# Mixer A's part of the sample row: from between the gate groups to around mixer B's near tiles

## The chip, the cores and the metric

The kernel runs on all 8 cores of one Trainium2 chip. Each core runs the same program on its own part of the data, and the cores exchange nothing. The metric is the device time of the slowest core, in microseconds (us); a value is the median of several executions.

## What is computed

One layer of a decoder with two attention mixers side by side, for a prompt of 512 tokens and for 8 samples (one new token each with a past of 512). Cut to what matters here:

```python
h = rmsnorm(x, g_pre)
qa, ka, va, fa, za, qb, kb, vb, zb, ga, gb = jnp.split(h @ w_in, cuts, axis=-1)
# mixer A: forgetting attention, 8 heads of 64, over pages of the cache for the sample
# mixer B: dilated attention, 3 groups of 4 heads, windows (128, 512, 2048), dilations (1, 4, 16)
o_a, o_b, state = attend(...)
u_a = (o_a * silu(za)) @ w_br_a
u_b = (o_b * silu(zb)) @ w_br_b
merged = sigmoid(ga) * u_a + sigmoid(gb) * u_b
x = x + rmsnorm(merged @ w_out, g_post)
x = x + sigmoid(x @ w_ple_gate) * rmsnorm(p_i @ w_ple, g_ple)
# the sample's attention of mixer A (fox_sample), for one new token:
s = einsum("nqhd,nkhd->nhqk", q, k) * 64 ** -0.5 + cT[:, :, P:, None] - cT[:, :, None, :]
o = einsum("nhqk,nkhd->nqhd", softmax(s), v)      # k, v: 512 cached tokens and the new one
```

## The kernel before

Each core holds all 512 prompt tokens' normalised inputs (`h_hi`, `h_lo`), computes the shared keys and values for all of them, and carries 64 prompt tokens and one sample of its own (`OWN` = 66 columns) through the rest. The weights come in 76 tiles of 128 x 1024. Every tile is loaded by SP into `w_raw`, rounded by ScalarE into `w_hi` (`hi_part`, L962), its rest is taken by VectorE into `w_lo` (`lo_part`, L1144), and TensorE takes three products for every product (hi·hi, lo·hi, hi·lo; `product`, L606). Loading, converting and multiplying go round two rings of buffers: `RAW` (5, later 9) and `SPLIT` (4, then 6 from tile 39, then 8 from tile 52, the first tile of `br0`). A conversion waits until TensorE is through with the tile that had the buffer before.

The order of work is one hand-written list, `SCHED` (L75). Each engine walks through it in a program of its own, in order, and waits on semaphores for the others. A step with tiles (`KO`, `KN0`, `G1`, ...) is a projection; the others are pieces of attention. TensorE's small products go to two PSUM banks in turn (`TURNS`): a turn may begin when the turn before the last one has been copied out (`used`, `moved`). ScalarE and VectorE convert ahead of TensorE: by the rule `split_at`, three tiles ahead, later five, then seven; the last four tiles before a long wait (`LONG_WAIT`, tiles 52 to 55, those of the branches) are converted by hand-placed code.

The stretch that matters, in the order of `SCHED`, with TensorE's work:

- **Near tiles**: `KO` (tiles 32 to 35), `KN0`, `KN1` (36, 37), `tKO`, `vtB` (transposes), `VN0`, `VN1` (38, 39). The projections of mixer B.
- `sB0`: scores of mixer B's first pair of heads; `vtN`; `G1` (40 to 43, a gate group); `pB0`: transposed probabilities; `sB1`: scores of the second pair.
- `srow`: the sample's logits as rows on 8 (A) and 4 (B) partitions: transposes of `lg_a` (L913) and `lg_b` (L919), and the new token's own logits by products with `selfq_a` (L921) and `selfq_b` (L923). `G2` (44 to 47) follows; at its first tile `rows_exp` (ScalarE, L1004, L1006) and `rows_normalized` (VectorE, L1322, L1323) make the softmax of both rows.
- `oB0`: outputs of the first pair (L835, L837, L838); `pB1`; `sprob`: the rows' probabilities back onto 128 partitions (A: L929, L934; B: L932, L936); `oB1`; `sval`: the products of the probabilities with the cached values (A: L943, from `kv_past`, 512 columns; B: L948, from `kv_buf`).
- `G3` (48 to 51) with `own_heads` after its first tile (L763, L765: each head's own columns), which gives the turn `ssum`. VectorE's `gated` then makes `oT`, `sig_z`, `og` (L1359) and, once ScalarE has `og_hi`, `og_lo`. Only then may `br0` (52 to 54) and `br1` (55 to 57) begin on TensorE.

On ScalarE, step `sprob` converts the four tiles of `LONG_WAIT`; step `sval` loads the table for Sigmoid and takes it of `zT` (L1113) and of the first three gate groups (L1116). On VectorE, step `sprob` copies the probabilities and then takes `w_lo` of the four tiles; step `sval` selects the heads' columns out of `svalA` and `svalB` (L1475).

Of the kernel before, what the change touches and what calls it, by code (L numbers as in the profile page):

```python
# [88 lines left out]
for _s in SCHED:  # L89
# [3 lines left out]
                   else ["outa", "outb"] if _s == "out1" else ["fin1a", "fin1b"] if _s == "fin1" else [_s] if (TILES_OF[_s] and _s != "out0") or _s[:3] == "gen" else [])  # L93
    TURNS_OF[_s] = {"vtB": ["vtB0", "vtB1"], "pB0": ["pB0", "pB0n"], "pB1": ["pB1", "pB1n"], "qbcB": ["qbcB", "qbcC"],
                    "srow": ["rowA", "rowB"], "sval": ["svalA", "svalB"], "sprob": ["sprob"]}.get(
# [134 lines left out]
def build(nc, A, O):  # L230
    with ExitStack() as ctx:
# [350 lines left out]
        def _(pe):  # L582
# [258 lines left out]
            for s in SCHED:  # L841
# [66 lines left out]
                elif s == "srow":  # L908

                    pe.wait_ge(S["lga"], 1)  # L910
# [3 lines left out]
                    ins.then_inc(S["use"], 1)  # L914
                    pe.wait_ge(S["self_in"], 1)
# [4 lines left out]
                    for k in range(AP_):  # L920
                        mm(b[0:AH, NSLOT:NSLOT + 1], heads_of(k, AH), selfq_a[:, k:k + 1], start=k == 0, stop=k == AP_ - 1)  # L921
                    for k in range(BP):
                        ins = mm(b[0:BH, NSLOT + 2:NSLOT + 2 + BG], heads_of(k, BH), selfq_b[:, k:BG * BP:BP], start=k == 0, stop=k == BP - 1)  # L923
                    ins.then_inc(S["use"], 1)
                elif s == "sprob":
                    pe.wait_ge(S["pns"], 2)
                    b = open_turn("sprob")
                    for k in range(PAGES):
                        nc.tensor.transpose(b[:, k * AH:(k + 1) * AH], row_a[:, k * P:(k + 1) * P], ident[0:AH, 0:AH])  # L929
# [3 lines left out]
                    for k in range(AP_):  # L933
                        mm(b[:, 48 + k:49 + k], sel(k, AH), row_a[:, PAST:PAST + 1], start=True, stop=True)  # L934
                    for k in range(BP):
                        ins = mm(b[:, 52 + k * BG:52 + (k + 1) * BG], sel(k, BH), row_b[:, NSLOT:NSLOT + BG], start=True, stop=True)  # L936
                    ins.then_inc(S["use"], 1)
                elif s == "sval":

                    moved(pe, "sprob")  # L940
                    b = open_turn("svalA")
                    for p in range(PAGES):
                        ins = mm(b[0:AH, 0:AW], prob_s[:, p * AH:(p + 1) * AH], kv_past[:, p, AW:2 * AW], start=p == 0, stop=p == PAGES - 1)  # L943
                    ins.then_inc(S["use"], 1)
# [7 lines left out]
        def _(act):  # L952
# [49 lines left out]
            def rows_exp():  # L1002
                act.wait_ge(S["rowx"], 1)
                af(row_a[:, :], row_a[:, :], ACT.Exp, bias=st_a[:, 0:1], accum_out=st_a[:, 1:2]).then_inc(S["exs"], 1)  # L1004
                act.wait_ge(S["rowx"], 2)
                af(row_b[:, :], row_b[:, :], ACT.Exp, bias=st_b[:, 0:1], accum_out=st_b[:, 1:2]).then_inc(S["exs"], 1)  # L1006
# [28 lines left out]
            for s in SCHED:  # L1035
                for i in range(TILES_OF[s]):
                    for n in split_at(TILE0[s] + i, "ACT"):
                        hi_part(n)
                    if s == "QA" and i == 2:
                        forget_parts()  # L1040
                    if s == "G2" and i == 0:
                        rows_exp()
# [64 lines left out]
                elif s == "sprob":  # L1107
                    for n in LONG_WAIT:
                        hi_part(n)
                elif s == "sval":  # L1110

                    moved(act, "tz")
                    af(sig_z[:, :, :], zT[:, :, :], ACT.Sigmoid).then_inc(S["sigm"], 1)  # L1113
                    for g in ("G0", "G1", "G2"):
# [20 lines left out]
        def _(dve):  # L1135
# [182 lines left out]
            def rows_normalized():  # L1318

                for k, (st, row) in enumerate(((st_a, row_a), (st_b, row_b))):  # L1320
                    dve.wait_ge(S["exs"], k + 1)
                    link(V.reciprocal(st[:, 2:3], st[:, 1:2]))  # L1322
                    V.tensor_scalar(row[:, :], row[:, :], st[:, 2:3], None, ALU.mult).then_inc(S["pns"], 1)  # L1323
# [69 lines left out]
            for s in SCHED:  # L1393
                for i in range(TILES_OF[s]):
                    for n in split_at(TILE0[s] + i, "DVE"):
                        lo_part(n)
                    if s == "QA" and i == 2:
                        forget_log()
                    if s == "G2" and i == 0:
                        rows_normalized()  # L1400
# [50 lines left out]
                elif s == "srow":  # L1451
# [143 lines left out]
```

## Time and profile before

| | us |
|---|---|
| median of 3 runs (250.62 to 251.38) | 250.83 |
| the profiled execution | 250.86 |
| its span, first to last instruction, on the slowest core (core 5) | 249.1 |
| spans of the eight cores | 245.1 to 249.1 |
| TensorE busy | 228.0 (92%) |
| TensorE weight loads | 171.1 (69%) |
| VectorE busy | 165.0 (66%) |
| ScalarE busy | 130.2 (52%) |
| DMA engines, mean throughput | 203 GB/s |

Times in the profile are counted from the span's start. A line number such as L606 is that of the kernel before. The profiled execution took 1.76 us more than its span, and stands within 0.03 us of the median. TensorE runs below its full clock in some stretches: the profile gives the granted clock as a share of 2.4 GHz, and its lower level, 1.2 GHz, is 0.5; a value between means that both occurred in the stretch. Start times of rows on one core can be compared directly, and the start of a row less the start of the one before it is the time that the earlier one kept the engine.

### The profile page before, as it was taken

The page shows a single profiled execution, that of the slowest core. Times are in us where ns is not written, and L with a number is a line of the kernel's source. Part 1 is how long each engine was busy: PE and PEld are TensorE (multiplying, and loading weights), DVE is VectorE, ACT ScalarE, POOL GpSimd, SP SyncE. Part 2 cuts the span into 40 slices and gives each one's busy share as a digit, 9 for nine tenths or more (in the row PEclk, how much of TensorE's full clock was granted, in tenths as well). Part 3 has the DMA queues.
Part 4 walks back from the last instruction along what each step waited for, and adds up shares of the span by engine and source line. Part 5 has one row for each costly group of instructions (what it writes and reads, how often), then busy time and mean ns, then how long its engine had stood idle before and what let it go on. Part 6 is the DMA issues. An engine that isn't in the chain of part 4 may idle for free.

```text
span 249.1 us, 3756 instructions; the slowest of 8 cores (245.1 to 249.1 us)
## 1 busy us (share of the span) xinstructions
PE 228.0 (92%) x1418; PEld 171.1 (69%) x1418; DVE 165.0 (66%) x297; ACT 130.2 (52%) x196; POOL 38.0 (15%) x52
## 2 busy tenths in 40 slices
PE   7697999988999999989999999997999994996994
PEld 5487949945986969676969969964672652553573
DVE  1586997987435714740385868649975499779762
ACT  3768278326325512842371267553974395392821
POOL 2031179200000018494000000000000030000000
PEclk9999999999999999999999999999988999799599
DMA  4997859999903837999989978967557259995001
GB/s 99 293 267 269 238 154 277 178 217 304 323 18 120 251 137 182 285 225 168 184 146 294 330 282 243 313 216 213 208 170 244 95 150 282 353 203 150 0 1 42
DMA packets 17302, 50.60 MB, mean 203 GB/s; under 512 B 4689, under 2 KB 4949, under 8 KB 17140
## 3 DMA queue, kind: packets, MB, share of 16 engines
q1 hardware_dynamic: 14836, 43.12, 59.2%
q0 software_dynamic: 2160, 7.21, 12.6%
q8 instruction: 11, 0.18, 0.3%
q14 instruction: 7, 0.06, 0.1%
q10 hardware_dynamic: 288, 0.04, 0.1%
HBM read 49.38 MB, written 3.32 MB: 212 GB/s over the span
## 4 chain that ended last, share of the span: by engine, by line
PE 56%; DVE 23%; ACT 7%; issue 5%; DMA 4%; SPq 3%; DVEq 0%; ACTq 0%
PE pj L606 41%; DVE w_lo L1144 11%; ACT w_hi L962 4%; DMA xT<-in_xT 4%; SPq L468 3%; PE tr L835 2%; PE tr L943 2%; PE sc L796 1%; PE tr L772 1%; PE sc L795 1%; PE tr L784 1%; DVE probT L1292 1%; PE tr L816 1%; PE tr L619 1%; PE sc L806 1%
## 5 line engine op out<-in xcount | busy, mean ns | idle before, releaser
L1144 DVE TENSOR_TENSOR w_lo<-w_raw,w_hi 128x1024 fp32r<-128x1024 f32 x75 | 89.3, 1220 | 27.0 <-ACT w_hi L962 26.8
L962 ACT ACTIVATE w_hi<-w_raw 128x1024 fp32r<-128x1024 f32 x75 | 76.6, 1051 | 26.3 <-PE pj L606 22.2
L606 PE MATMUL pj<-h_hi,w_hi 128*128 128x258 f32 (+2 forms) x224 | 64.3, 287 | 1.1 <-DVE w_lo L1174 1.1
L606 PE MATMUL pj<-h_hi,w_lo 128*128 128x258 f32 (+2 forms) x224 | 63.1, 282 | 0.0
L606 PE MATMUL pj<-h_lo,w_hi 128*128 128x258 f32 (+2 forms) x224 | 62.8, 281 | 0.0
L606 PEld LDWEIGHTS pj<-h_hi,w_hi 128*128 128x128 f32 x224 | 42.4, 189 | 4.1 <-issue 1.5
L606 PEld LDWEIGHTS pj<-h_lo,w_hi 128*128 128x128 f32 x224 | 42.6, 190 | 0.0
L606 PEld LDWEIGHTS pj<-h_hi,w_lo 128*128 128x128 f32 x224 | 42.5, 190 | 0.0
L606 PE MATMUL pj<-w_hi,h_hi 128*66 128x512 f32 x72 | 28.9, 402 | 1.0 <-DVE w_lo L1144 1.0
L606 PE MATMUL pj<-w_hi,h_lo 128*66 128x512 f32 x72 | 28.3, 394 | 0.0
L606 PE MATMUL pj<-w_lo,h_hi 128*66 128x512 f32 x72 | 28.3, 392 | 0.0
L606 PE MATMUL pj<-w_hi,m_hi 128*66 128x512 f32 (+1 forms) x40 | 15.4, 385 | 2.7 <-DVE st_a L1334 2.2
L1033 ACT ACTIVATE prob<-prob,neg_max 128x512 f32<-128x512 f32 (+1 forms) x6 | 4.7, 778 | 23.9 <-DVE neg_max L1261 15.4
L606 PEld LDWEIGHTS pj<-w_hi,h_hi 128*66 128x66 f32 x72 | 9.8, 136 | 9.6 <-DVE w_lo L1144 2.3
L606 PE MATMUL pj<-w_lo,m_hi 128*66 128x512 f32 (+1 forms) x40 | 15.5, 387 | 0.0
L606 PE MATMUL pj<-w_hi,m_lo 128*66 128x512 f32 (+1 forms) x40 | 15.3, 382 | 0.0
L606 PEld LDWEIGHTS pj<-w_hi,h_lo 128*66 128x66 f32 x72 | 9.8, 136 | 6.8
L606 PEld LDWEIGHTS pj<-w_lo,h_hi 128*66 128x66 f32 x72 | 9.8, 137 | 5.6
L562 POOL DMA_DIRECT2D x_own<-in_xo x1 | 0.6, 598 | 82.5 <-PE pj L606 82.5
L1169 DVE SCALAR_TENSOR_TENSOR h_lo<-xT,g_pre,h_hi 128x514 fp32r<-128x514 f32 x8 | 6.0, 752 | 6.8 <-ACT h_hi L970 6.8
L606 PEld LDWEIGHTS pj<-w_hi,m_hi 128*66 128x66 f32 x40 | 6.0, 150 | 6.0 <-issue 4.5
L1261 DVE CUSTOM_DVE_ANT_0 prob<-mask,sc 128x512 f32<-128x512 f32 x4 | 2.7, 682 | 10.4 <-PE sc L796 10.4
(299 smaller groups left out, 323.1 us busy)
## 6 DMA issues: line engine op xcount, KB each, us to landing
w_raw<-in_w SPq DMA_DIRECT2D x75, 512.0 KB, 7.0
xT<-in_xT SPq DMA_DIRECT2D x8, 257.0 KB, 7.5
out_buf<-in_buf POOLq DMA_DIRECT2D x6, 256.0 KB, 11.8
out_buf<-in_buf POOLq DMA_DIRECT2D x3, 254.0 KB, 12.6
toep<-gen_dram POOLq DMA_DIRECT2D x4, 176.0 KB, 9.1
w_raw<-in_w SPq DMA_DIRECT2D x2, 256.0 KB, 6.9
kv_buf<-in_buf POOLq DMA_DIRECT2D x2, 256.0 KB, 6.7
x_own<-in_xo POOLq DMA_DIRECT2D x1, 264.0 KB, 5.7
```

What stands on the lines that cost most here:

```text
L468: sp.dma_start(xT[:, c, :], A["xT"][:, c, :]).then_inc(s_x[c], 16)
L606: ins = mm(out, lhs[a], rhs[b], start=first and i == 0, stop=last and i == 2)
L619: return mm(out, col.to_broadcast([P, P]), ident, start=True, stop=True)
L772: ins = nc.tensor.transpose(b[:, k * OWN:(k + 1) * OWN], src, ident[0:OWN, 0:OWN])
L784: ins = nc.tensor.transpose(b[:, k * P:(k + 1) * P], v[:, LEAD_IN + k * P:LEAD_IN + (k + 1) * P], ident)
L835: ins = mm(b[:, 0:P], v[:, p, k, :], probT[u % 2][:, k, :], start=k == 0, stop=u < AP_ and k == KB - 1)
L943: ins = mm(b[0:AH, 0:AW], prob_s[:, p * AH:(p + 1) * AH], kv_past[:, p, AW:2 * AW], start=p == 0, stop=p == PAGES - 1)
L962: af(hi_of(n)[:, :], raw(n)[:, :], ACT.Copy).then_inc(S["hi"], 1)
L1033: af(prob[u % 2][:, 0:w], prob[u % 2][:, 0:w], ACT.Exp, bias=nm, scale=-1.0, accum_out=den[:, 0, u % 2:u % 2 + 1]).then_inc(S["ex"], 1)
L1144: V.tensor_tensor(lo_of(n)[:, :], raw(n)[:, :], hi_of(n)[:, :].bitcast(F32), ALU.subtract).then_inc(S["lo_v"], 1)
L1169: V.scalar_tensor_tensor(h_lo[:, c, :], xT[:, c, :], g_pre[:, c:c + 1], h_hi[:, c, :].bitcast(F32), ALU.mult, ALU.subtract).then_inc(S["hl ...
L1261: tt(out=prob[i][:, 0:SEQ], in0=mask[:, :], in1=b[:, :], scale=-1.0, scalar=3e38, op0=ALU.add, op1=ALU.min, accum_out=nm(0)).then_inc(S["m ...
```

## The change

The part of the sample that belongs to mixer A gets steps of its own, ahead of mixer B's. `rowA` (logits and the new token's own logit, the latter in a turn of its own, `rowS`) stands before `KO`; the exponential of row A at the third tile of `KO` on ScalarE and its scaling at the fourth on VectorE; `sprobA` stands between `KN0` and `KN1`; `svalA` between `vtB` and `VN0`. `srow`, `sprob` and `sval` keep mixer B's half. The other part of the edit: of the four tiles of `LONG_WAIT`, the first two are converted in `sprob` as before, the other two in `sval`, on ScalarE behind the table load and the Sigmoid of `zT`, on VectorE behind the selection out of `svalB`.

```diff
          "pA1", "vtA2", "KA3", "gen3", "slots", "oA1", "sA2", "VA3", "qbcA", "zA", "pA2", "vtA3", "tQB", "KB0", "qbcB", "oA2", "sA3", "tz", "VB0", "G0", "pA3",
-         "KB1", "oA3", "later", "VB1", "KO", "KN0", "KN1", "tKO", "vtB", "VN0", "VN1", "sB0", "vtN", "G1", "pB0", "sB1", "srow", "G2", "oB0",
+         "KB1", "oA3", "later", "VB1", "rowA", "KO", "KN0", "sprobA", "KN1", "tKO", "vtB", "svalA", "VN0", "VN1", "sB0", "vtN", "G1", "pB0", "sB1", "srow", "G2", "oB0",
...
-                    "srow": ["rowA", "rowB"], "sval": ["svalA", "svalB"], "sprob": ["sprob"]}.get(
+                    "rowA": ["rowA", "rowS"], "srow": ["rowB"], "sval": ["svalB"], "sprob": ["sprob"]}.get(
...
-                elif s == "srow":
-
-                    pe.wait_ge(S["lga"], 1)
+                elif s == "rowA":
+
+                    moved(pe, "later")
                     b = open_turn("rowA")
                     for k in range(PAGES):
                         ins = nc.tensor.transpose(b[0:AH, k * P:(k + 1) * P], lg_a[:, k, :], ident)
                     ins.then_inc(S["use"], 1)
+                    pe.wait_ge(S["self_a"], 1)
+                    b = open_turn("rowS")
+                    for k in range(AP_):
+                        ins = mm(b[0:AH, 0:1], heads_of(k, AH), selfq_a[:, k:k + 1], start=k == 0, stop=k == AP_ - 1)
+                    ins.then_inc(S["use"], 1)
+                elif s == "srow":
+
+                    pe.wait_ge(S["lga"], 1)
                     pe.wait_ge(S["self_in"], 1)
...
-                    for k in range(AP_):
-                        mm(b[0:AH, NSLOT:NSLOT + 1], heads_of(k, AH), selfq_a[:, k:k + 1], start=k == 0, stop=k == AP_ - 1)
+                    ins.then_inc(S["use"], 1)
+                elif s == "sprobA":
+                    pe.wait_ge(S["pns"], 1)
+                    b = open_turn("sprobA")
+                    for k in range(PAGES):
+                        nc.tensor.transpose(b[:, k * AH:(k + 1) * AH], row_a[:, k * P:(k + 1) * P], ident[0:AH, 0:AH])
+                    for k in range(AP_):
+                        ins = mm(b[:, 48 + k:49 + k], sel(k, AH), row_a[:, PAST:PAST + 1], start=True, stop=True)
                     ins.then_inc(S["use"], 1)
...
                     b = open_turn("sprob")
-                    for k in range(PAGES):
-                        nc.tensor.transpose(b[:, k * AH:(k + 1) * AH], row_a[:, k * P:(k + 1) * P], ident[0:AH, 0:AH])
...
-                    for k in range(AP_):
-                        mm(b[:, 48 + k:49 + k], sel(k, AH), row_a[:, PAST:PAST + 1], start=True, stop=True)
...
-                elif s == "sval":
-
-                    moved(pe, "sprob")
+                elif s == "svalA":
+
+                    moved(pe, "sprobA")
                     b = open_turn("svalA")
                     for p in range(PAGES):
                         ins = mm(b[0:AH, 0:AW], prob_s[:, p * AH:(p + 1) * AH], kv_past[:, p, AW:2 * AW], start=p == 0, stop=p == PAGES - 1)
                     ins.then_inc(S["use"], 1)
+                elif s == "sval":
+
+                    moved(pe, "sprob")
                     b = open_turn("svalB")
                     for g in range(BG):
...
+                    if s == "KO" and i == 2:
+                        row_a_exp()
                     if s == "G2" and i == 0:
-                        rows_exp()
+                        row_b_exp()
...
                 elif s == "sprob":
-                    for n in LONG_WAIT:
+                    for n in LONG_WAIT[:2]:
                         hi_part(n)
                 elif s == "sval":
 
                     moved(act, "tz")
                     af(sig_z[:, :, :], zT[:, :, :], ACT.Sigmoid).then_inc(S["sigm"], 1)
+                    for n in LONG_WAIT[2:]:
+                        hi_part(n)
                     for g in ("G0", "G1", "G2"):
                         emptied(act, g)
                     af(gates[:, 0:3, :], gates[:, 0:3, :], ACT.Sigmoid).then_inc(S["sigm"], 1)
...
+                    if s == "KO" and i == 3:
+                        row_normalized(0)
                     if s == "G2" and i == 0:
-                        rows_normalized()
+                        row_normalized(1)
...
-                elif s == "srow":
+                elif s == "rowA":
                     b = turned(dve, "rowA")
                     used(V.tensor_copy(row_a[:, 0:PAST], b[0:AH, :]), "rowA")
+                    b = turned(dve, "rowS")
+                    used(V.tensor_copy(row_a[:, PAST:PAST + 1], b[0:AH, 0:1]), "rowS")
+                    moved(dve, "rowA")
+                    moved(dve, "rowS")
+                    V.tensor_reduce(st_a[:, 0:1], row_a[:, :], AX.X, ALU.max, negate=True).then_inc(S["rowx"], 1)
+                elif s == "srow":
                     b = turned(dve, "rowB")
                     V.tensor_copy(row_b[:, 0:NSLOT], b[0:BH, 0:NSLOT])
-                    V.tensor_copy(row_a[:, PAST:PAST + 1], b[0:AH, NSLOT:NSLOT + 1])
                     used(V.tensor_tensor(row_b[:, NSLOT:NSLOT + BG], b[0:BH, NSLOT + 2:NSLOT + 2 + BG], self_bias[:, :], ALU.add), "rowB")
-                    moved(dve, "rowA")
                     moved(dve, "rowB")
-                    V.tensor_reduce(st_a[:, 0:1], row_a[:, :], AX.X, ALU.max, negate=True).then_inc(S["rowx"], 1)
                     V.tensor_reduce(st_b[:, 0:1], row_b[:, :], AX.X, ALU.max, negate=True).then_inc(S["rowx"], 1)
+                elif s == "sprobA":
+                    b = turned(dve, "sprobA")
+                    V.tensor_copy(prob_s[:, 0:PAGES * AH], b[:, 0:PAGES * AH])
+                    used(V.tensor_copy(self_s[:, 0:AP_], b[:, 48:48 + AP_]), "sprobA")
...
-                    w = PAGES * AH + 2 * BH
-                    V.tensor_copy(prob_s[:, 0:w], b[:, 0:w])
+                    v, w = PAGES * AH, PAGES * AH + 2 * BH
+                    V.tensor_copy(prob_s[:, v:w], b[:, v:w])
                     V.tensor_copy(prob_s[0:SLOTS[2], w:w + BH], b[0:SLOTS[2], w:w + BH])
-                    used(V.tensor_copy(self_s[:, 0:AP_ + BP * BG], b[:, 48:48 + AP_ + BP * BG]), "sprob")
+                    used(V.tensor_copy(self_s[:, AP_:AP_ + BP * BG], b[:, 52:52 + BP * BG]), "sprob")
                     dve.wait_ge(S["logo"], 16)
-                    for n in LONG_WAIT:
+                    for n in LONG_WAIT[:2]:
                         lo_part(n)
-                elif s == "sval":
-
-                    for turn, row, n, w in (("svalA", row_a, AH, AW), ("svalB", row_b, BH, BO)):
-                        b = turned(dve, turn)
-                        used(V.tensor_tensor(row[:, 0:w], b[0:n, 0:w], const[0:n, C_SEL:C_SEL + w], ALU.mult), turn)
+                elif s in ("svalA", "sval"):
+                    turn, row, n, w = ("svalA", row_a, AH, AW) if s == "svalA" else ("svalB", row_b, BH, BO)
+                    b = turned(dve, turn)
+                    used(V.tensor_tensor(row[:, 0:w], b[0:n, 0:w], const[0:n, C_SEL:C_SEL + w], ALU.mult), turn)
+                    if s == "sval":
+                        for n in LONG_WAIT[2:]:
+                            lo_part(n)
```

`rows_exp` and `rows_normalized` are cut into the part for row A and that for row B; nothing else in them changes. No DMA and no load or store is moved, and SP and GpSimd have the same rows in the same order.

TensorE between the transposes of `vB` (end of `vtB`) and the first tile of `VN0`; `kv_past` holds the cached values, `prob_s` the probabilities, of mixer A here. A piece of the difference:

```order
 L772 MATMUL tr<-const,kvO_tok 128x66 x4
 L784 MATMUL tr<-const,vB 128x128 x8
+L953 MATMUL tr<-kv_past,prob_s 8x512 x4
 L606 MATMUL pj<-h_hi,w_hi_61 128x130
 L606 MATMUL pj<-h_lo,w_hi_61 128x130
```

The four products of the sample with the cached values have come in between; the row here is 512 columns by four, and was behind `oB1` before. The transposes and the small products of row A have likewise come in before `KO` and between `KN0` and `KN1`.

ScalarE from the copies of `oB0`'s outputs to the rounding of `og`, before:

```order
L1101 ACTIVATE oT<-tr 64x64
L1102 ACTIVATE oT<-tr 64x64
L962 ACTIVATE w_hi_94<-w_raw_69 128x1024
L962 ACTIVATE w_hi_95<-w_raw_70 128x1024
L962 ACTIVATE w_hi_82<-w_raw_71 128x1024
L962 ACTIVATE w_hi_62<-w_raw_72 128x1024
L1101 ACTIVATE oT<-tr 64x64
L1102 ACTIVATE oT<-tr 64x64
L1113 ACT_TABLE_LOAD
L1113 ACTIVATE sig_z<-zT 128x396
L1116 ACTIVATE gates<-gates 66x1536
L1047 ACTIVATE og_hi<-og 128x396
```

and now:

```order
L1118 ACTIVATE oT<-tr 64x64
L1119 ACTIVATE oT<-tr 64x64
L975 ACTIVATE w_hi_94<-w_raw_69 128x1024
L975 ACTIVATE w_hi_95<-w_raw_70 128x1024
L1118 ACTIVATE oT<-tr 64x64
L1119 ACTIVATE oT<-tr 64x64
L1130 ACT_TABLE_LOAD
L1130 ACTIVATE sig_z<-zT 128x396
L975 ACTIVATE w_hi_82<-w_raw_71 128x1024
L975 ACTIVATE w_hi_62<-w_raw_72 128x1024
L1135 ACTIVATE gates<-gates 66x1536
L1064 ACTIVATE og_hi<-og 128x396
```

Tiles 54 and 55 (`w_hi_82`, `w_hi_62`) have moved behind the copies of `oB1`, the table load and `sig_z`.

VectorE from the last copy out of turn `sprob` to `oT`, before:

```order
L1467 COPY self_s<-tr 128x10
L1144 TENSOR_TENSOR w_lo_96<-w_raw_69,w_hi_94 128x1024
L1144 TENSOR_TENSOR w_lo_97<-w_raw_70,w_hi_95 128x1024
L1144 TENSOR_TENSOR w_lo_153<-w_raw_71,w_hi_82 128x1024
L1144 TENSOR_TENSOR w_lo_66<-w_raw_72,w_hi_62 128x1024
L1475 TENSOR_TENSOR row_a<-tr,const 8x512
L1475 TENSOR_TENSOR row_b<-tr,const 4x256
L1344 TENSOR_TENSOR self_s<-self_s,v_self 128x4
```

and now:

```order
L1495 COPY self_s<-tr 128x6
L1163 TENSOR_TENSOR w_lo_96<-w_raw_69,w_hi_94 128x1024
L1163 TENSOR_TENSOR w_lo_97<-w_raw_70,w_hi_95 128x1024
L1502 TENSOR_TENSOR row_b<-tr,const 4x256
L1163 TENSOR_TENSOR w_lo_153<-w_raw_71,w_hi_82 128x1024
L1163 TENSOR_TENSOR w_lo_66<-w_raw_72,w_hi_62 128x1024
L1363 TENSOR_TENSOR self_s<-self_s,v_self 128x4
```

The selection for row A has left this place (it stands before `VN0`'s conversions now), and the second pair of tiles stands between the selection for row B and the four short operations ahead of `oT`.

## Rows read from the trace of the kernel before

**Rows 1.** Busy time by stretch, core 5: PE, PEld, DVE, ACT, POOL, granted clock, DMA, GB/s.

```profile
149.60:154.90 5.30, 5.30 (x49) 5.29 (x48) 4.65 (x5) 4.47 (x5) 0.00 (x0) 1.00 0.86 235
...
184.30:192.40 8.10, 8.10 (x28) 2.82 (x27) 5.55 (x8) 4.80 (x7) 0.00 (x0) 0.79 0.63 205
```

**Rows 2.** TensorE's timeline, core 5: start, us, line, tiles, [idle before and its releaser].

```profile
169.75 0.65 PE L816 MATMUL tr<-const,prob 128*128 128x128 f32 x4 [0.86 <-DVE prob L1285]
...
172.71 0.60 PE L913 MATMUL tr<-const,lg_a 128*8 128x128 f32 x4 [0.83 <-DVE probT L1292]
173.14 0.50 PE L919 MATMUL tr<-const,lg_b 128*4 128x128 f32 x3
173.57 0.34 PE L921 MATMUL tr<-selfq_a,const 128*8 128x1 f32 x8
173.77 0.24 PE L923 MATMUL tr<-selfq_b,const 128*4 128x3 f32 x4
...
179.56 1.05 PE L835 MATMUL tr<-probT,vB_tok 128*128 128x128 f32 x8
...
180.90 0.27 PE L816 MATMUL tr<-const,prob 128*128 128x128 f32 x1
```

**Rows 3.** The chain that ended last, core 5, 182.4 to 197 us: start, us, what.

```profile
182.49 0.38 PE tr L929 x4
...
183.01 0.89 PE tr L934 x8
183.91 0.45 PE tr L936 x4
184.35 1.09 PE tr L835 x8
...
186.17 4.89 PE tr L943 x8
191.06 1.38 PE tr L948 x6
...
195.49 0.19 DVE oT L1352 x2
...
196.53 0.58 DVE og L1359
```

**Rows 4.** TensorE's timeline of core 4, products with the cached values.

```profile
184.35 3.60 PE L943 MATMUL tr<-kv_past,prob_s 128*8 128x512 f32 x8
187.79 0.38 PE L948 MATMUL tr<-kv_buf,prob_s 128*4 128x256 f32 x1
```

**Rows 5.** TensorE's timeline of core 0, the outputs of the second pair of heads.

```profile
182.00 2.08 PE L835 MATMUL tr<-probT,vB_tok 128*128 128x128 f32 x8
...
184.86 1.02 PE L943 MATMUL tr<-kv_past,prob_s 128*8 128x512 f32 x1
```

**Rows 6.** ScalarE's timeline, core 5.

```profile
155.82 1.31 ACT L1093 ACTIVATE vB_tok<-tr 128x512 f32<-128x512 f32 x2
...
181.57 3.90 ACT L962 ACTIVATE w_hi<-w_raw 128x1024 fp32r<-128x1024 f32 x4
186.20 0.22 ACT L1101 ACTIVATE oT<-tr 64x64 f32<-64x64 f32 x1 [0.73 <-PE tr L838]
...
186.67 1.28 ACT L1113 ACT_TABLE_LOAD   x1
187.97 0.53 ACT L1113 ACTIVATE sig_z<-zT 128x396 f32<-128x396 f32 x1
```

**Rows 7.** VectorE's timeline, core 5.

```profile
184.65 4.61 DVE L1144 TENSOR_TENSOR w_lo<-w_raw,w_hi 128x1024 fp32r<-128x1024 f32 x4
...
192.82 0.14 DVE L1344 TENSOR_TENSOR self_s<-self_s,v_self 128x4 f32<-128x4 f32 x1
...
193.33 0.16 DVE L1349 TENSOR_REDUCE self_s<-self_v 128x2 f32<-128x6 f32 x1
...
198.65 7.05 DVE L1144 TENSOR_TENSOR w_lo<-w_raw,w_hi 128x1024 fp32r<-128x1024 f32 x6 [0.38 <-ACT w_hi L962]
```

More of the change, by code:

```diff
@@ L1000, in forget_parts, with row_a_exp, row_b_exp @@
                 af(fr[:, :], fa[:, :], ACT.Exp, scale=-1.0).then_inc(S["fl"], 1)
-            def rows_exp():
+            def row_a_exp():
                 act.wait_ge(S["rowx"], 1)
                 af(row_a[:, :], row_a[:, :], ACT.Exp, bias=st_a[:, 0:1], accum_out=st_a[:, 1:2]).then_inc(S["exs"], 1)
+            def row_b_exp():
                 act.wait_ge(S["rowx"], 2)
@@ L1316, in tail_base, with row_normalized @@
                 dve.wait_ge(S["base"], k + 1)
[L1318 to L1323, printed above, removed]
+            def row_normalized(k):
+                st, row = ((st_a, row_a), (st_b, row_b))[k]
+                dve.wait_ge(S["exs"], k + 1)
+                link(V.reciprocal(st[:, 2:3], st[:, 1:2]))
+                V.tensor_scalar(row[:, :], row[:, :], st[:, 2:3], None, ALU.mult).then_inc(S["pns"], 1)
             def low_own(s):
```

## The prediction

> **What bounds the kernel now.** I read the busy time by stretch first, then the chain that ended last, then each engine's timeline around the moved steps.
>
> Through the near tiles TensorE is the bound. From 149.60 to 154.90 it is busy 5.30 of 5.30 us at a granted clock of 1.00, full speed [rows 1]. VectorE and ScalarE are busy too (4.65 and 4.47), but with conversions that run ahead. What is added to TensorE here lengthens this stretch by its own time.
>
> From the scores of mixer B on, waits alternate with work. TensorE stands 0.86 us until the first pair's probabilities are scaled, and 0.83 us until they are copied out of their bank [rows 2]. These waits end a chain that begins with `sB0` itself, so a later `sB0` moves them and does not fill them.
>
> From 182.49 until the sums that release `oT` the chain lies wholly on TensorE [rows 3]: `sprob` to 184.35, `oB1` to 186.17, the products with A's cached values (L943) to 191.06, those with B's to 192.44, then `G3`'s first tile and `own_heads`, whose sums release `oT` at 195.49; `og` starts at 196.53. That is where the change takes work away. The four conversions of `LONG_WAIT` lie beside it: ScalarE has them from 181.57 for 3.90 us [rows 6], VectorE from 184.65 for 4.61 us [rows 7], over before L943 ends. They are hidden now by L943.
>
> Part of this stretch is slow for a reason of its own. From 184.30 to 192.40 the granted clock averages 0.79, a mixture of the two levels [rows 1]. Before it TensorE had stood idle several times and done small products. On this core L943 keeps TensorE 4.89 us, where core 4 gives it 3.44 (from 184.35 to 187.79) [rows 3, 4].
>
> Behind `og`, VectorE converts six tiles without a pause from 198.65 for 7.05 us [rows 7]. So everything behind moves with `og`, and the sum is made for the start of `og`: how much earlier or later than 196.53.
>
> **Added ahead of `sB0`, all on the path.**
> - `rowA`: transposes 0.43 us (172.71 to 173.14) and the new token's products 0.20 (173.57 to 173.77) [rows 2]: 0.63.
> - `sprobA`: L929 0.38 and L934 0.90 (183.01 to 183.91) [rows 3]: 1.28.
> - `svalA`: bounds are 3.44 us at full clock (core 4) [rows 4] and 4.89 (core 5) [rows 3]. I take 3.44, since the clock here is 1.00 and TensorE is dense.
> - A new wait. `svalA` needs the bank that ScalarE empties with the first of its two copies of `vB_tok`, 1.31 us for both [rows 6]. One copy is 0.66 us, of which the second set of transposes covers some 0.3: estimate 0.35, bounds 0 and 0.66. Behind it in TensorE's queue stand `VN0` and everything else.
>
> Sum 5.7 us. VectorE's copies and maximum for row A, ScalarE's exponential and the scaling fall between conversions of `KO`, which run three tiles ahead: I cost them at nothing. Where that cover fails, `sprobA` waits; the nearest row is the 0.86 us wait for scaled probabilities [rows 2]. VectorE's selection out of `svalA` blocks its queue until `svalA` is done; behind it stands tile 43's conversion, which `G1` needs only at its last tile: nothing. No DMA and no load is moved.
>
> **Taken away behind `sB0`** (times as in the trace before, so without the 5.7).
> - `srow` loses 0.63 us, so `G2`, `oB0` and `pB1` come 0.63 earlier. VectorE and ScalarE lose row A's part here too, so the second pair's scaling keeps up. `sprob` starts at 182.49 - 0.63 = 181.86.
> - `sprob` keeps L932 (0.14, from 182.87 to 183.01) and L936 (0.44) [rows 3]: ends at 182.5 with some 0.05 for its start.
> - `oB1` took 1.82 us (184.35 to 186.17) [rows 3]; at full clock the same products of `oB0` took 1.34 (179.56 to 180.90) [rows 2]. It ends at 183.85 at full clock.
> - B's values, 1.38 [rows 3], end at 185.2, where before it was 192.44: 7.2 us earlier. If TensorE alone counted, the change would gain 7.2 - 5.7 = 1.5.
>
> **But it does not**, because of what the second pair of conversions now stands behind. On ScalarE, from the end of `oB1`: 0.50 to the table load (186.17 to 186.67), 1.30 for the load (to 187.97), 0.53 for `sig_z` [rows 3, 6]: 186.2. Then tiles 54 and 55 at 3.90 / 4 = 0.98 each [rows 6]: 187.2 and 188.15. On VectorE a tile takes 4.61 / 4 = 1.15 [rows 7]: 187.2 to 188.35, then to 189.5. Behind that the four short operations, 0.67 (192.82 to 193.49) [rows 7]: 190.15. TensorE's sums have been there since about 188. From `oT` to `og` 1.04 us [rows 3]: `og` starts at 191.2, that is 5.3 us earlier than 196.53.
>
> Net: +5.7 - 5.3 = +0.4. This is with `oB1` at full clock. With its 1.82 us of this trace it is +0.9, as `oB1` stands on the path to ScalarE. I take +0.5, nearer to the first: what low clock remains depends on the core. What is late next is `og_lo`: it ends 1.74 us behind the start of `og` (198.65 less 0.38 idle) [rows 3, 7], at 192.95, and `G3`, begun at 185.2 and some 7 us long with `own_heads`, ends at about 192.2, so `br0` waits some 0.7 us where it now follows at once.
>
> **A rule against the trace.** The table load now stands in the chain. The row shows it taking the engine 1.28 us, and ScalarE went from the last copy to the load and on to the Sigmoid without a further gap (186.67, 187.97) [rows 6]; the sum has 1.30. The Trainium skill, in "ScalarE: Activation LUTs", section "What ACT_TABLE_LOAD costs", says that every switch also costs a drain of about 1380 ns beside the load's 1283. By that rule the sum would be about +1.9 in place of +0.5; the row of this case speaks against the drain.
>
> **The sum against the runs.** The profiled execution took 250.86, its span 249.1 and 1.76 around it, within 0.03 of the median. 250.86 + 0.5 = 251.4 us. A measurement of this kernel can tell about 0.3% (0.75 us) from no change: from 250.1 to 251.6 is "same".
>
> **Rivals.**
> 1. *The gain of TensorE is kept.* If the second pair does not hold `og` back (the table load overlaps, or VectorE gets its tiles earlier), `own_heads` sets `oT` as now: `og` 196.53 - 192.44 = 4.1 us behind the end of B's values, 189.3, which is 7.2 earlier: net -1.5, 249.4 us. For it: conversions are hidden today. Against it: both queues are in order, and the pair's place behind the table load is fixed. Chance 0.13.
> 2. *Slower: the low clock catches `oB1`.* L943 leaves the slow stretch, but `oB1` stays behind the same small products and waits for `probT`, and it now releases ScalarE's chain. On core 0 it took 2.86 us (182.00 to 184.86) [rows 5] against 1.34 [rows 2]: 1.5 more, 252.8 us. It decides if the clock falls before `oB1` on a core as late as core 5; there the window shows the fall from 184.30 on [rows 1]. For it: low clock in this stretch on core 0 and core 5. Against it: core 4 was at full speed and fewer small products are left. Chance 0.18.
> 3. *`sprobA` waits for row A's scaling* (exponential and scaling queued behind conversions): up to 0.86 [rows 2], 252.2 us. Chance 0.05.
> 4. *A drain behind the last copy, ahead of the load or the Sigmoid*, of about a second load's length (1.28) [rows 6]: 252.6 us. Against it: no such gap in the row. The Trainium skill's section named above would have it so. Chance 0.04.
>
> The forecast, +0.2 to +1.1 with its bounds, 251.0 to 252.0, has 0.60.
>
> **How the numbers follow.** Faster is rival 1: 0.13. Of the forecast's 0.60, 0.39 lies under 251.6: same 0.39. The rest, 0.21 of the forecast and rivals 2 to 4, is slower: 0.48. The range goes from 250.3, leaving out rival 1, to 253.0, which takes in rivals 2 to 4: some 0.16 is left out.
>
> **What would show it.** Right: `svalA` 3.4 to 3.6 us in the near stretch at clock 1.00 with a wait of a few tenths ahead; `sB0` 5.5 to 5.9 us later than before; ScalarE's tiles 54 and 55 directly behind `sig_z`, VectorE idle until it has them; `oT` following VectorE's four short operations without a wait for TensorE; TensorE idle before `br0`. Wrong: `sB0` later by under 5 or over 6.5 us; `oT` waiting for TensorE's sums (rival 1); `oB1` over 2 us (rival 2); an idle TensorE before `sprobA` (rival 3).

## The result and the profile after

Slower: the changed kernel took 254.45 us (median), the kernel before 251.23 in the same comparison; the ratio is 1.0106 with a 95% interval from 1.0083 to 1.013, some 2.7 us. The forecast was 251.4, its range ended at 253.0. (A median here is over all executions of a comparison; a ratio leaves out those in which the cores of a die take some per cent longer, which happens with the kernel before too.)

The profiled execution took 254.84 us. Span and granted clock of three cores of the changed kernel:

```profile
core 0: 251.1 us, clock 0.973
...
core 5: 246.1 us, clock 0.979
...
core 7: 253.0 us, clock 0.966
```

Core 7 is the slowest, core 5 the fastest of the eight, 6.9 us ahead of it. I divide each core's span at three points: where `rowA` begins (before the change: where `KO` begins), the start of `sB0`, and the start of `og`. The starts of `sB0` and `og`, before and after, for cores 0 to 7:

```
sB0 before  158.9 159.3 162.3 160.2 160.2 161.7 160.8 160.4
sB0 after   171.3 169.3 171.1 167.1 168.9 165.6 167.7 173.2
og  before  195.4 194.2 197.2 195.1 193.4 196.5 194.0 195.3
og  after   201.0 199.0 200.8 196.7 198.6 195.3 197.3 202.9
```

**From `sB0` to `og`** it is 33.2 to 36.5 us before and 29.7 after, on all eight cores. On core 5, on which the prediction was worked out, 34.9 became 29.7: 5.2 us earlier, where 5.3 was forecast. The loss is ahead of `sB0`. **From `rowA` or `KO` to `sB0`** it was 17.6 us on core 5 before. After, it is 23.7 on core 5 and 24.8 to 28.1 on the others, where 17.6 + 5.7 = 23.3 was forecast.

For the slowest core the terms add up (core 5 before, core 7 after): its way to `KO` +1.1, from there to `sB0` +10.5, to `og` -5.2, behind `og` -2.5 (52.6 to 50.1), together +3.9 us, the difference of the spans (249.1, 253.0). The last term is no effect that I can give to the change: behind `og` the cores took 50.1 to 52.6 us before and 50.0 to 52.0 after. It goes with the clock: cores with one fall to 0.5 between `og` and 242 us (core 2 before; 0, 2 and 7 after) took 50.0 to 50.2 us there, the others, with two, 50.8 to 52.6. That cores 0, 2 and 7 are those that stood low longest in the near stretch may be no accident, but no run tests it.

What differs between core 5 and core 7 stands in the busy time by stretch. The columns are the stretch, its length, busy time of TensorE, its weight loads, VectorE, ScalarE and GpSimd with counts of instructions, then the granted clock, the DMA share and GB/s. Core 7, after:

```profile
146.01:151.56 5.55, 5.55 (x25) 3.34 (x26) 4.76 (x6) 4.03 (x6) 0.00 (x0) 1.00 0.39 103
151.56:154.32 2.76, 2.76 (x26) 2.69 (x25) 2.51 (x4) 2.73 (x5) 0.00 (x0) 1.00 0.74 202
155.73:161.04 5.31, 5.31 (x26) 5.31 (x27) 2.75 (x6) 0.51 (x1) 0.00 (x0) 0.50 1.01 299
161.04:163.21 2.17, 2.17 (x14) 1.79 (x13) 0.60 (x4) 0.94 (x3) 0.00 (x0) 0.50 0.98 395
163.21:167.88 4.67, 4.67 (x9) 0.73 (x9) 0.00 (x0) 1.54 (x2) 0.00 (x0) 0.76 0.14 54
167.88:173.39 5.51, 5.51 (x49) 5.51 (x50) 3.33 (x4) 1.06 (x1) 0.00 (x0) 1.00 0.29 95
```

and core 5, after, over the same work:

```profile
150.00:156.00 6.00, 5.92 (x55) 5.62 (x55) 5.59 (x11) 3.46 (x7) 0.00 (x0) 1.00 0.93 282
156.00:160.30 4.30, 4.23 (x13) 1.12 (x14) 0.23 (x4) 2.05 (x3) 0.00 (x0) 1.00 0.98 324
160.30:165.59 5.29, 5.29 (x48) 5.29 (x49) 3.32 (x4) 1.06 (x1) 0.00 (x0) 1.00 0.34 127
```

Which work stands in these stretches is in the chain of work that ended last, core 7 (start, us, engine, tile, line, count):

```profile
145.29 0.44 PE tr L913 x4
145.73 0.28 PE tr L918 x8
146.01 8.31 PE pj L606 x48
154.32 0.34 PE tr L935 x4
154.66 1.07 PE tr L937 x8
155.73 5.32 PE pj L606 x24
161.04 0.46 PE tr L772 x4
161.50 1.71 PE tr L784 x8
163.21 4.67 PE tr L953 x8
167.88 5.51 PE pj L606 x48
173.39 0.91 PE sc L806 x2
```

L935 and L937 are `sprobA`; the 24 products behind it are `KN1`. They take 5.32 us at 0.50, 0.22 us each; the 48 products of `VN0` and `VN1`, of the same shape, take 5.51 us at 1.00, 0.115 each. TensorE never stops: it is busy 5.31 of 5.31 us, at half clock (0.50 is the lower of its two levels, 1.2 GHz). `svalA` (L953) then takes 4.67 at 0.76. The clock is back at 1.00 before it ends.

Seven of the eight cores have such a fall between 150 and 170 us. It begins 0.9 to 3.3 us behind the start of `sprobA` and lasts 3.5 to 10.4 us. On cores 1, 3, 4 and 6 the clock is back within 0.2 us of the start of `svalA`, on core 3 before it, and `svalA` takes its full-clock time; on cores 0, 2 and 7 it is back 2.3 to 2.7 us behind that start. Before the change no core left 1.00 in this stretch. What it costs is to be read against core 5, whose TensorE did the same at full clock:

```profile
155.00 0.43 PE L772 MATMUL tr<-const,kvO_tok 66*128 66x66 f32 x4
155.27 1.32 PE L784 MATMUL tr<-const,vB 128*128 128x128 f32 x8
156.65 3.59 PE L953 MATMUL tr<-kv_past,prob_s 128*8 128x512 f32 x8
```

On core 7 that is 24 x (0.222 - 0.115) = 2.6 us in `KN1`, 2.17 - 1.59 = 0.6 in the two sets of transposes (161.04 to 163.21, against 155.00 to 156.59), and 4.67 - 3.59 = 1.1 in `svalA`: 4.3 in all, of the 28.1 - 23.7 = 4.4 by which core 7 takes longer. Cores 0 and 2 take 28.1 too; the smallest loss of a core that fell is 1.2.

Behind `sB0` the chain is the one forecast. ScalarE of core 7, after (start, us, engine, line, operation, tiles, shapes, idle time before it and what ended it); `sig_z` and the tiles 54 and 55 behind the table load:

```profile
195.86 0.22 ACT L1119 ACTIVATE oT<-tr 64x64 f32<-64x64 f32 x1
196.10 1.28 ACT L1130 ACT_TABLE_LOAD   x1
197.39 0.54 ACT L1130 ACTIVATE sig_z<-zT 128x396 f32<-128x396 f32 x1
197.83 1.99 ACT L975 ACTIVATE w_hi<-w_raw 128x1024 fp32r<-128x1024 f32 x2
```

VectorE of core 7 in the same stretch:

```profile
197.11 0.41 DVE L1502 TENSOR_TENSOR row_b<-tr,const 4x256 f32<-4x256 f32 x1 [0.45 <-PE tr L961]
198.91 2.36 DVE L1163 TENSOR_TENSOR w_lo<-w_raw,w_hi 128x1024 fp32r<-128x1024 f32 x2 [1.39 <-ACT w_hi L975]
201.19 0.15 DVE L1363 TENSOR_TENSOR self_s<-self_s,v_self 128x4 f32<-128x4 f32 x1
...
201.91 0.24 DVE L1371 TENSOR_TENSOR oT<-tr,self_s 128x6 f32<-128x6 f32 x2
...
202.89 0.57 DVE L1378 TENSOR_TENSOR og<-oT,sig_z 128x396 f32<-128x396 f32 x1
```

VectorE stands 1.39 us until ScalarE has tile 54, `oT` follows the four short operations without a wait, and `br0` waits, on TensorE:

```profile
204.69 0.45 PE L606 MATMUL pj<-w_hi,og_hi 128*66 128x512 f32 x1 [0.35 <-DVE og_lo L1380]
```

### The profile page after: what moved, and what is told of

Same layout as the page of the kernel before. It is cut to its first block, busy times and chain, and to the rows that moved or that the text cites. A ratio compares the mean times of both kernels' runs of the same rounds, so it can differ in the third digit from the quotient of the medians.

```text
span 253.0 us, 3761 instructions; the slowest of 8 cores (246.1 to 253.0 us)
## 1 busy us (share of the span) xinstructions
PE 231.1 (91%) x1418; PEld 174.7 (69%) x1418; DVE 165.6 (65%) x299; ACT 129.6 (51%) x196; POOL 38.0 (15%) x52
## 4 chain that ended last, share of the span: by engine, by line
PE 55%; DVE 24%; ACT 8%; issue 5%; DMA 4%; SPq 2%; DVEq 0%; ACTq 0%
PE pj L606 41%; DVE w_lo L1163 12%; ACT w_hi L975 5%; DMA xT<-in_xT 4%; PE tr L835 2%; PE tr L953 2%; SPq L468 2%; PE sc L796 1%; PE tr L784 1%; PE sc L795 1%; PE tr L619 1%; PE tr L772 1%; PE tr L816 1%; DVE probT L1311 1%; PE sc L806 1%
## 5 line engine op out<-in xcount | busy, mean ns | idle before, releaser
L606 PE MATMUL pj<-h_hi,w_hi 128*128 128x258 f32 (+2 forms) x224 | 66.2, 295 | 0.6 <-DVE w_lo L1193 0.6
L606 PE MATMUL pj<-h_hi,w_lo 128*128 128x258 f32 (+2 forms) x224 | 65.0, 290 | 0.0
L606 PE MATMUL pj<-h_lo,w_hi 128*128 128x258 f32 (+2 forms) x224 | 64.6, 289 | 0.0
L606 PEld LDWEIGHTS pj<-h_hi,w_hi 128*128 128x128 f32 x224 | 44.2, 198 | 4.4 <-issue 2.4
L606 PEld LDWEIGHTS pj<-h_lo,w_hi 128*128 128x128 f32 x224 | 44.4, 198 | 0.0
L606 PEld LDWEIGHTS pj<-h_hi,w_lo 128*128 128x128 f32 x224 | 44.3, 198 | 0.0
L606 PE MATMUL pj<-w_hi,m_hi 128*66 128x512 f32 (+1 forms) x40 | 14.7, 367 | 2.7 <-DVE st_a L1353 2.2
L606 PE MATMUL pj<-w_lo,m_hi 128*66 128x512 f32 (+1 forms) x40 | 14.5, 363 | 0.0
L606 PE MATMUL pj<-w_hi,m_lo 128*66 128x512 f32 (+1 forms) x40 | 14.5, 362 | 0.0
L1280 DVE CUSTOM_DVE_ANT_0 prob<-mask,sc 128x512 f32<-128x512 f32 x4 | 2.7, 683 | 10.4 <-PE sc L796 10.4
```

The costliest lines, as they stand in the source:

```text
L606: ins = mm(out, lhs[a], rhs[b], start=first and i == 0, stop=last and i == 2)
L1280: tt(out=prob[i][:, 0:SEQ], in0=mask[:, :], in1=b[:, :], scale=-1.0, scalar=3e38, op0=ALU.add, op1=ALU.min, accum_out=nm(0)).then_inc(S["m ...
```

## The experiments

My theory after the result, C: a run of very small products on TensorE, with narrow projections (130 columns) on both sides, is followed by half clock, which slows all that stands behind it until wide products come (the last part did not hold, see runs 3 and 4). Rivals: W, the work moved there costs its own time and no more; V, the 512-column products of `svalA` bring the clock down; P, the conversions in two pairs cost the time (theory S in the expectations; their "rival D" is V in run 3, W in run 4, and V again in run 6). Each time stands against that of the kernel before in the same comparison. For the experiments I give the number of cores that fell between 150 and 170 us.

**1. Pairs undone** (the changed kernel; all four conversions of `LONG_WAIT` together again):

```diff
-                    for n in LONG_WAIT[:2]:
+                    for n in LONG_WAIT:
...
-                    for n in LONG_WAIT[2:]:
-                        hi_part(n)
```

> The changed kernel with the four branch tiles converted together in step sprob, as before. Theory S (the second pair stands in the chain behind the table load): og comes closer to the scores of mixer B (first L806) than the 29.7 us of the changed kernel, about 28.9, and the time falls by about 0.8 us. Rival (the pair is hidden behind TensorE's own_heads sums): 29.7 stays and the time is unchanged within 0.3. In either, the near stretch keeps its low clock on most cores, since it lies before this edit.

Measured: 254.8 us (254.04 to 255.59) against 251.9; ratio 1.0115, interval 1.002 to 1.021. From `sB0` to `og` it is 28.8 us on all cores, 0.9 less than in the changed kernel; all 8 cores fell, for 3.5 to 10.4 us. The forecast fall of the time by 0.8 us is not seen, but the interval is almost 5 us wide and could not show it. P fell as the cause of the loss: without the pairs the kernel is still slower than before. What `oT` waits for now is TensorE (core 3: 1.07 us for `own_heads`, which waited 0.78 us for VectorE's selection of row B, now behind four conversions).

**2. The pairs alone** (the kernel before, converted in two pairs):

```diff
-                    for n in LONG_WAIT:
+                    for n in LONG_WAIT[:2]:
...
+                    for n in LONG_WAIT[2:]:
+                        hi_part(n)
```

> The kernel before with the pairing alone. Theory S: VectorE takes the second pair behind row B's selection, 2.3 us in front of the four short operations that had 2.0 us to spare, so oT is 0.3 to 0.6 us late and the time is 0.3 to 0.6 us above before. Rival: no change. No core shows a granted clock below 1.00 in the near stretch (149 to 162 us).

Measured: 252.62 us against 251.9 in the medians; ratio 0.9987, interval 0.9934 to 1.0041. No core fell in the near stretch. On the one core without a fall from 176 to 200 us, `sB0` to `og` is 33.5 us, where before it is 33.2 to 33.3 without one. So the pairs by themselves cost some 0.2 us in the profile, below the forecast 0.3 to 0.6, and nothing that the time can show.

**3. Values back** (the changed kernel with `svalA` behind `oB1` again):

```diff
-"KN0", "sprobA", "KN1", "tKO", "vtB", "svalA", "VN0",
+"KN0", "sprobA", "KN1", "tKO", "vtB", "VN0",
...
-"oB1", "sval",
+"oB1", "svalA", "sval",
```

> The changed kernel with svalA (products with A's cached values) back behind oB1; rowA and sprobA stay early. Theory C (sprobA's small products between KN0 and KN1 bring the clock down): seven or so of eight cores still show a fall within 3.5 us of sprobA, KN1 takes about 5.3 us instead of 2.66 on them. Rival D (the stretch with svalA brings it down): no core falls in the near stretch. Time under C: within 1 us of the changed kernel; under D: about 250 to 251.

Measured: 257.07 us (256.46 to 258.29); ratio 1.0219, interval 1.0125 to 1.0313. No faster than the change, with less work in the near stretch (the two intervals just touch); within 1 us of its 254.45 had been expected. Six cores fell, three of them (0, 1, 3) to beyond 170. Core 3:

```profile
150.00:156.00 6.00, 6.00 (x44) 5.91 (x43) 5.96 (x10) 4.38 (x5) 0.00 (x0) 0.77 0.92 270
156.00:162.00 6.00, 6.00 (x32) 5.96 (x32) 1.22 (x5) 1.41 (x4) 0.00 (x0) 0.50 0.96 287
162.00:168.00 6.00, 6.00 (x30) 6.00 (x30) 1.82 (x3) 2.13 (x3) 0.00 (x0) 0.50 0.40 145
168.00:174.00 6.00, 6.00 (x27) 4.97 (x26) 1.64 (x3) 0.00 (x0) 0.00 (x0) 0.53 0.25 90
```

V fell: without `svalA` the clock falls all the same. On cores 0, 1 and 3 it stays low through `VN0` and `VN1` and is back 2.3 to 2.7 us behind the start of `sB0`, whose first products are 512 columns wide. On cores 2, 4 and 6 it is back after 3.5 to 6.9 us, at 159.1 to 160.5, with `sB0` still some 5 us away: wide products are not needed for it.

**4. Added small products** (the kernel before; `sprobA`'s four transposes and four one-column products on constants, between `KN0` and `KN1`):

```diff
+                        for k in range(PAGES):
+                            nc.tensor.transpose(b[:, k * AH:(k + 1) * AH], const[0:AH, C_SEL + k * P:C_SEL + (k + 1) * P], ident[0:AH, 0:AH])
+                        for k in range(AP_):
+                            mm(b[:, 48 + k:49 + k], sel(k, AH), const[0:AH, C_SEL + k:C_SEL + k + 1], start=True, stop=True)
```

> The kernel before with a copy of sprobA's eight instructions (four 8 x 8 transposes, four one-column products, on constants, result overwritten) between KN0 and KN1 and nothing else; it adds work whose result nobody reads. Theory C: most cores show a granted clock of 0.5 for several us from within 3.5 us of them on, and the time rises by 1.3 us for the instructions and up to 3 more for the clock: 252.5 to 255. Rival D: the clock stays 1.00, time +1.3: 252.3 or less.

Measured: 261.36 us (259.55 to 262.77) against 251.9; ratio 1.0353, interval 1.0249 to 1.0457: +8.9 us by the ratio for 1.28 us of instructions, well above the 252.5 to 255 that C had forecast. All eight cores fell, `sB0` began at 162.6 to 171.6. The two latest stood low for 20.5 us. Core 2, one of them:

```profile
156.00:162.00 6.00, 6.00 (x32) 5.96 (x32) 0.60 (x4) 2.28 (x5) 0.00 (x0) 0.50 0.93 290
162.00:168.00 6.00, 6.00 (x30) 6.00 (x30) 2.69 (x3) 1.26 (x2) 0.00 (x0) 0.50 0.27 91
```

The other six were back after 3.5 to 6.9 us, before any product of 512 columns. Core 6, whose `VN0` began at 157.21 and `sB0` at 163.14:

```profile
155.00:158.30 3.30, 3.30 (x20) 3.25 (x19) 0.69 (x5) 1.64 (x5) 0.00 (x0) 0.50 0.96 283
158.50:163.00 4.50, 4.50 (x43) 4.50 (x42) 2.70 (x3) 1.70 (x2) 0.00 (x0) 1.00 0.79 257
```

W fell: nothing of the change is in this kernel except these eight instructions.

**5. Values in the waits** (the changed kernel; `sprobA` between the first two tiles of `G1`, `svalA` in two halves, into a bank of the projections, where TensorE stood idle ahead of `pB0` and of `srow`; row A's selection follows on VectorE in `sprob`, and ScalarE has its four conversions together, VectorE its in pairs):

```diff
-"KN0", "sprobA", "KN1", "tKO", "vtB", "svalA", "VN0", "VN1", "sB0", "vtN", "G1", "pB0", "sB1", "srow",
+"KN0", "KN1", "tKO", "vtB", "VN0", "VN1", "sB0", "vtN", "sprobA", "G1", "svA0", "pB0", "sB1", "svalA", "srow",
...
+JOBS_OF["svA0"], TURNS_OF["svA0"], TURNS_OF["svalA"] = ["svalA"], [], []
```

> The changed kernel with row A's small products (sprobA) between the first two tiles of G1 instead of between KN0 and KN1, the products with A's cached values in two halves in TensorE's two waits (before pB0 and before srow), the selection for row A while VectorE waits for sprob, and of LONG_WAIT all four tiles rounded by ScalarE in sprob, VectorE's part still in two pairs. Theory C (only small products among the narrow projections bring the clock down): near stretch at 1.00 on all cores, the first pB0 about 2.7 us later than before and oB1 about 0.3 to 1 later, og 1 to 2.8 us earlier than before: 248.5 to 250 us, ratio 0.99 to 1.00. Rival (any small products in mid-stream bring it down): low clock inside G1 and after on most cores, 252 us or more.

Measured: 248.43 us in the profiled execution, the lowest of four (up to 262.31), with no interval; run 10 repeats it. The clock is 1.00 on all eight cores from 140 to 170 and on to about 208 us, `sB0` to `og` 31.4 us. TensorE of core 4 (the projections' rows between them left out):

```profile
166.62 0.41 PE L764 MATMUL tr<-const,row_a 8*128 8x8 f32 x4
166.90 1.03 PE L766 MATMUL tr<-row_a,const 8*128 8x1 f32 x8
...
172.15 1.88 PE L962 MATMUL pj<-kv_past,prob_s 128*8 128x512 f32 x4
...
176.02 1.89 PE L956 MATMUL pj<-kv_past,prob_s 128*8 128x512 f32 x4
```

The same small products (L764, L766), now between 512-column tiles, bring no fall. The two halves, 1.9 us each, stand where TensorE waited 0.86 and 0.83 us [rows 2]; by that some 1.7 of their 3.8 us costs nothing (worked out, not measured alone).

**6. Added wide products** (the kernel before; four fp32 products of 512 columns between `vtB` and `VN0`, where `svalA` stands in the change):

```diff
+                            for p in range(PAGES):
+                                mm(b[0:AH, 0:AW], ident[:, p * AH:(p + 1) * AH], kv_past[:, p, AW:2 * AW], start=p == 0, stop=p == PAGES - 1)
```

> The kernel before with a copy of svalA's four products of 512 columns (result overwritten) between vtB and VN0; it adds work whose result nobody reads. Theory C: clock 1.00 in the near stretch on all cores, sB0 3.5 us later, time +3.5. Rival D: several cores fall to 0.5 behind it, more than +3.5.

Measured: 256.59 us in the profiled execution, the lower of two. Runs 6, 7 and 8 stand in one comparison that gives no interval, so I read them by the clock and not by the time. No core fell; core 4, from the added products on:

```profile
158.00:163.00 5.00, 5.00 (x22) 1.96 (x20) 1.71 (x5) 1.64 (x3) 0.00 (x0) 1.00 0.97 287
163.00:168.00 5.00, 5.00 (x41) 4.53 (x40) 1.81 (x3) 1.06 (x1) 0.00 (x0) 1.00 0.68 226
```

They cost their own 3.6 us of TensorE (158.15 to 161.7) and no clock: V fell here too.

**7. Only the one-column products** (run 4 without the transposes; 1.11 us):

```diff
+                        for k in range(AP_):
+                            mm(b[:, 48 + k:49 + k], sel(k, AH), const[0:AH, C_SEL + k:C_SEL + k + 1], start=True, stop=True)
```

> The kernel before with the four one-column products alone (no transposes) between KN0 and KN1, on constants, result overwritten. If they are what brings the clock down, most cores fall within 3.5 us as in dummy_probs; if it takes the whole of the small products, few or none do. Own time 0.9 us.

Measured: 262.94 us in the profiled execution, the lowest of four. Seven cores fell; only core 7 did not. Core 5 (its added products begin at 152.04):

```profile
152.00:156.00 4.00, 4.00 (x24) 3.94 (x22) 4.00 (x5) 2.00 (x3) 0.00 (x0) 0.61 1.04 303
156.00:162.00 6.00, 6.00 (x32) 5.96 (x32) 0.62 (x5) 2.27 (x5) 0.00 (x0) 0.50 0.92 289
162.00:170.00 8.00, 8.00 (x40) 8.00 (x39) 2.75 (x3) 1.27 (x2) 0.00 (x0) 0.50 0.42 114
```

Four products of one column are enough.

**8. As much time in dense products** (six products of 512 columns, 1.5 us, in the same place as in runs 4 and 7):

```diff
+                        for c in range(6):
+                            mm(b[0:OWN, :], h_hi[:, c, 0:OWN], h_hi[:, c, LEAD_IN:NT], start=c == 0, stop=c == 5)
```

> The kernel before with six dense products of 512 columns (1.4 us, result overwritten) in the same place between KN0 and KN1. Theory C: no core falls in the near stretch, time +1.4. Rival (any insertion there that delays the near tiles lets the clock fall): falls as with the small products.

Measured: 255.16 us in the profiled execution, the lowest of three; no core fell. Core 5:

```profile
152.00:156.00 4.00, 4.00 (x32) 3.49 (x32) 3.76 (x5) 3.05 (x4) 0.00 (x0) 1.00 0.95 206
156.00:163.00 7.00, 6.92 (x65) 6.71 (x64) 3.69 (x8) 3.54 (x6) 0.00 (x0) 1.00 0.95 337
```

An interruption of the projections of the same length, in the same place, does nothing to the clock if its products are wide. It is what the added products are that counts. The one-column products also use 8 of 128 partitions, those here all 128; the runs do not separate the two.

**9. `sprobA` in the gate group** (run 3 with one move more: `sprobA` between the first two tiles of `G1`):

```diff
-"KN0", "sprobA", "KN1",
+"KN0", "KN1",
...
+                    if s == "G1" and i == 1:
+                        probs_a()
```

> values_back with one thing changed: sprobA stands between the first two tiles of G1 instead of between KN0 and KN1. Theory C (the place among the narrow projections is what matters): no core falls in the near stretch, sB0 0.6 to 1 us later than before, time 3 us or more below values_back, 250 to 253. Rival (the small products bring the clock down wherever they stand): falls within G1 on most cores and a time as of values_back.

Measured: 248.31 us against 251.68; ratio 0.9871, interval 0.9811 to 0.9931. No core fell, `sB0` at 160.2 to 163.0, `sB0` to `og` 31.6 to 31.7, spans 244.3 to 246.5. Core 3, the slowest:

```profile
149.00:155.00 6.00, 6.00 (x52) 5.61 (x49) 5.53 (x7) 5.68 (x8) 0.00 (x0) 1.00 0.91 253
155.00:162.00 7.00, 6.92 (x65) 6.71 (x64) 4.93 (x10) 3.54 (x6) 0.00 (x0) 1.00 0.93 281
...
180.00:192.00 12.00, 11.49 (x64) 6.27 (x62) 8.27 (x15) 8.10 (x12) 0.00 (x0) 1.00 0.64 210
```

Against run 3 only the place of eight small instructions differs, and the ratio goes from 1.0219 to 0.9871, further down than the 250 to 253 us expected.

**10. Run 5 again, timed:**

> The same kernel as values_in_waits, to be timed in undisturbed executions. Theory C: clock 1.00 from 140 to 170 us on all cores again, og 31.3 us behind sB0, ratio to the kernel before 0.985 to 0.992. Rival (that its one clean profile was luck with the clock): ratio 0.995 or more.

Measured: 248.67 us against 251.68; ratio 0.9844, interval 0.9801 to 0.9887. No core fell from 140 to 170. This and run 9 are faster than both kernels; between the two the intervals do not decide.

## Why the prediction was wrong

**The step that failed** is the one that took the clock as given: "I take 3.44, since the clock here is 1.00 and TensorE is dense". The rows showed the clock of the kernel without `sprobA` in that place. `sprobA` itself changed it, and the sum had no term for what stood behind it: `KN1`, `tKO`, `vtB` and `svalA` wholly or in part at half clock, 1.2 to 4.5 us on seven of eight cores, 4.4 on the slowest, which sets the time. Runs 4 and 7 (small products alone: eight and seven cores), 6 and 8 (wide ones: none) and the pair 3 and 9 show it. The upper bound, 4.89 us for `svalA`, was right for that one term (4.67), but was never carried to its neighbours.

**The added work at full clock was right to 0.4 us**: core 5, which did not fall, shows +6.1 where the sum had 5.7 and the signs of being right ended at 5.9. By the starts of the rows `rowA` took 0.80 there (0.63 forecast), `sprobA` 1.38 (1.28) and `svalA` 3.53 (3.44). The wait for its bank, estimated 0.35, was there (engine, tile, line; what it waited for; us in total, times, longest):

```profile
PEld tr L953 <- ACT vB_tok L1110: 0.3, 1, 0.3
```

This is core 5; cores 0, 1 and 7 show the same 0.3. `sprobA` did not wait (rival 3): L935 follows the projections at once.

**What was taken away was right**, 5.3 forecast, 5.2 on core 5, and with it the reason: the second pair behind the table load holds `og`, not TensorE (rival 1 fell). On core 5 `KO` to `og` went from 52.5 to 53.4, +0.9: inside the forecast's +0.2 to +1.1, 0.4 us above the +0.5 taken. `br0` waits 0.35, where 0.7 was forecast. What the pair holds back was mis-sized: by the prediction `og` would start at 189.3 without it and at 191.2 with it, 1.9 us apart; run 1 shows 0.9, as `own_heads` is held up there too.

**The table load** took 1.28 us, `sig_z` follows at 197.39, and the last copy had ended at 196.08: no gap on either side. The Trainium skill, in "ScalarE: Activation LUTs", section "What ACT_TABLE_LOAD costs", would have a drain of about 1380 ns beside it. By that rule the stretch from `sB0` to `og`, forecast as 29.6, would be some 31.0; it is 29.7 on every core. The measurement decides (rival 4 fell).

**Rival 2 had half of the mechanism in the wrong place.** It feared low clock behind small products, at `oB1`. There every core is at 1.00 from 176 to 200 us after the change, where before 6 of 8 had fallen. By what the runs share, the fall went with row A's small products from the one place to the other. I had the link before me: "Before it TensorE had stood idle several times and done small products" [rows 1]. By calling TensorE dense here I went by the idle time alone; in the near stretch there was hardly any, and the clock fell.

**The range** took in +0.9 and 1.5 us of low clock on one short step, and no case of low clock over a whole row of tiles; so it ended 1.5 us short.

**Open.** Core 5 in the changed kernel, cores 5 and 7 in run 3 and core 7 in run 7 had the same instructions in the same order as the others and did not fall; nothing I looked at in their profiles says why. Nor is it shown why a fall lasts 3.5 us on one core and 20.5 on another. And the runs do not separate the narrow projections in front of the small products from those behind them; that it is the width of the neighbours that counts, and not something else about the place in `G1`, is argued from runs 5, 9 and 10, and from `rowA`, whose transposes and one-column products stand between products of 256 and of 512 columns and brought no fall.

## What to carry to other kernels

Before a piece is moved on TensorE, look at what it consists of, not only at how long it takes: very small products put among narrow ones were followed by half clock, for 3.5 to 20.5 us, and 1.28 us of them made the kernel 9 us slower. In this kernel the place between wide, dense products was free of it. And where a term rests on the granted clock of a stretch, price the whole stretch at the other level too, since the moved piece can be what changes it, and the slowest of eight cores sets the time.

## What the hardware showed that I had not expected

- The clock falls with TensorE without a gap: busy 5.31 of 5.31 us at 0.50 (core 7 after), 6.00 of 6.00 (runs 3, 4), 8.00 of 8.00 (run 7).
- The low clock can last: on core 3 of run 3 from 153 to 174 us, through `KN1`, `VN0` and `VN1`, 72 projections of 130 columns. It need not: of the 21 cores that fell in runs 3, 4 and 7, 13 were back before the first product of 512 columns.
- The same eight instructions (1.3 us) between `KN0` and `KN1` brought falls on 6 to 8 of 8 cores, and on none between two tiles of `G1`, 512 columns wide (runs 5, 9, 10).
- The fall between 176 and 200 us is gone: 6 of 8 cores before, none in the changed kernel or in runs 3, 5, 9 and 10 (in run 1 one core falls at 198, about when its `og` starts). That these share row A's small products taken out of `sprob` is what I go by; no run moved them alone. It is where run 9, which has `svalA` behind `oB1`, gains on the kernel before: `sB0` to `og` is 31.6 to 31.7 us on every core, where it was 33.2 to 36.5.
- A granted clock of 0.81 is no mixture of the two levels in these runs: on core 0 of run 3 it is 0.81 in stretches of 0.05 us too. It stands on cores 0 to 3 alone, in runs 1 to 4, 9 and 10, in long stretches before 140 us or after 204 us; none of the falls counted here is one.
